# A new order of work inside the token mixer of a two-layer trunk

### What is the reference?

```python
def _layer(x, mod, s0, rotate, ...):
    sh1, sc1, ga1, sh2, sc2, ga2 = jnp.split(mod, 6, axis=-1)
    h = _rms_norm(x, g_norm1) * (1.0 + sc1) + sh1
    proj = h @ w_in
    a, uv, p, r = jnp.split(proj, [2 * GROUP_W, 4 * GROUP_W, 5 * GROUP_W], axis=-1)
    ya = _conformer_conv(a, ...)      # a1 * sigmoid(a2), 31 taps, layer norm (mean, variance), silu, @ pw
    yb = _chunk_gmlp(uv, ...)         # u * (ws @ v per chunk of 128)
    yc = _multiscale_pool(p, ...)     # windows of 2, 4, 8, 16
    yd, s_new = _retention(r, ...)    # q, k rotated; att = (q k^T) * mask; o = att v + (q s) * q_dec
                                      # s = s * s_dec + (k * k_dec)^T v; norm of o (mean, variance); silu(g) * o
    x = x + ga1 * (jnp.concatenate([ya, yb, yc, yd], axis=-1) @ w_out)
    h = _rms_norm(x, g_norm2) * (1.0 + sc2) + sh2
    gt, up = jnp.split(h @ w_ffn_in, 2, axis=-1)
    x = x + ga2 * ((jax.nn.silu(gt) * up) @ w_ffn_out)
    return x, s_new
```

### What was edited?

Four things move, and no arithmetic is added or taken away. The last rotary product of the heads goes behind the first pool projection, and the four key transposes go one by one behind the first four groups of the values. In the eight chunks, the gate projections (`pe_sg`) go to chunks 1, 3, 5 and 6, the phases of the second conv tile to chunk 1, and the means, variances and modulation products to other chunks; ScalarE and VectorE follow in the same order, and ScalarE copies the first tile's phases ahead of the states. Retention's variances of the first half and means of the second half use the three-bank ring `big` in place of `solo`. One modulation product goes from the third to the second place of the gated branch, the first one that is made for layer 1 within layer 0's feed-forward goes from step 11 to step 12, and ScalarE does the squares of the second norm's second half in another order.

```diff
@@ -21,6 +21,7 @@
 MODS = [(l, cc) for l in range(DEPTH) for cc in FIRST_MODS + tuple(range(4, 12))]
+FFN_MODS_AT = (12, 15, 19, 23, 27, 31, 35)
 H1_AT = (3, 0)
...
@@ -349,6 +350,9 @@
+        o_mean_ring = (solo, big)
+        o_var_ring = (big, solo)
+
...
@@ -476,25 +480,26 @@
                     pe_mod(e, l, 4 + (u - 10) // 3)
-            pe_rope(e, l, 15)
...
-
-        def pe_key_transpose(e, l):
-            e.wait_ge(duo.by_act.sem, duo.by_act.at('rope', l, 15))
-            for h in range(4):
-                pT = turn.take(e, 'tp', l, h).bitcast(BF16)
-                if h == 0:
-                    e.wait_ge(sb_in.sem, sb_in.at())
-                for c in range(8):
-                    cs = slice(c * 128, (c + 1) * 128)
-                    ins = e.transpose(out=pT[:, cs], in_=QK[:, 0, h, cs], identity=ident)
-                ins.then_inc(turn.full.mark('tp', l, h), 1)
+                    if (ti, half) == (0, 0):
+                        pe_rope(e, l, 15)
+
+        def pe_key_transpose(e, l, h):
+            if h == 0:
+                e.wait_ge(duo.by_act.sem, duo.by_act.at('rope', l, 15))
+                e.wait_ge(sb_in.sem, sb_in.at())
+            pT = turn.take(e, 'tp', l, h).bitcast(BF16)
+            for c in range(8):
+                cs = slice(c * 128, (c + 1) * 128)
+                ins = e.transpose(out=pT[:, cs], in_=QK[:, 0, h, cs], identity=ident)
+            ins.then_inc(turn.full.mark('tp', l, h), 1)
...
@@ -504,6 +509,8 @@
                 ins.then_inc(big.full.mark('vv', l, c), 1)
+                if c < 4:
+                    pe_key_transpose(e, l, c)
...
@@ -603,13 +610,15 @@
             e.wait_ge(turn.by_act.sem, turn.by_act.at('o', l, ti, half))
-            psM = solo.take(e, 'o_mean', l, ti, half)
-            e.matmul(psM[:], lhsT=hbd[:], rhs=ob[:, ti, half, :], start=True, stop=True).then_inc(solo.full.mark('o_mean', l, ti, half), 1)
+            ring = o_mean_ring[half]
+            psM = ring.take(e, 'o_mean', l, ti, half)
+            e.matmul(psM[:], lhsT=hbd[:], rhs=ob[:, ti, half, :], start=True, stop=True).then_inc(ring.full.mark('o_mean', l, ti, half), 1)
...
             e.wait_ge(o_sq.sem, o_sq.at(l, ti, half))
-            psV = solo.take(e, 'o_var', l, ti, half)
-            e.matmul(psV[:], lhsT=hbd[:], rhs=ob[:, ti, half, :], start=True, stop=True).then_inc(solo.full.mark('o_var', l, ti, half), 1)
+            ring = o_var_ring[half]
+            psV = ring.take(e, 'o_var', l, ti, half)
+            e.matmul(psV[:], lhsT=hbd[:], rhs=ob[:, ti, half, :], start=True, stop=True).then_inc(ring.full.mark('o_var', l, ti, half), 1)
...
@@ -640,37 +649,33 @@
             for c in range(8):
-                if c < 4:
-                    pe_taps(e, l, c // 2, c % 2 * 2)
-                    if c == 0:
-                        pe_phases(e, l, 1)
-                elif c == 4:
+                if c == 1:
+                    pe_phases(e, l, 1)
+                    pe_sg(e, l, 0, 0)
+                elif c == 5:
                     pe_mod(e, l, late[0])
-                elif c == 5:
                     pe_sg(e, l, 0, 1)
...
                 elif c == 6:
+                    pe_sg(e, l, 1, 1)
                     pe_o_mean(e, l, 1, 0)
-                elif c == 7:
-                    pe_sg(e, l, 1, 1)
-                    pe_c_var(e, l, 0)
+                if c < 4:
+                    pe_taps(e, l, c // 2, c % 2 * 2)
                 if c < 7:
...
                     pe_taps(e, l, c // 2, c % 2 * 2 + 1)
-                    if c % 2:
-                        pe_sg(e, l, c // 2, 0)
+                    if c == 3:
+                        pe_sg(e, l, 1, 0)
                 elif c == 4:
                     pe_c_mean(e, l, 0)
-                elif c == 6:
+                elif c == 7:
+                    pe_c_var(e, l, 0)
                     pe_mod(e, l, late[1])
-                    pe_c_mean(e, l, 1)
-                elif c == 7:
                     pe_o_var(e, l, 0, 0)
+                    pe_o_var(e, l, 1, 0)
                 pe_read_out(e, l, c)
-                if c == 7:
-                    pe_o_var(e, l, 1, 0)
-                    pe_mod(e, l, late[2])
+            pe_c_mean(e, l, 1)
...
@@ -697,21 +702,22 @@
             branch(0, 0)
+            pe_mod(e, l, late[2])
             branch(1, 0)
...
             branch(0, 1)
+            pe_o_mean(e, l, 0, 1)
             pe_pw(e, l, 0, 0)
...
             pe_pm(e, l, 1, 0)
+            branch(1, 1)
+            pe_o_mean(e, l, 1, 1)
             pe_pw(e, l, 0, 1)
-            branch(1, 1)
-            pe_o_mean(e, l, 0, 1)
             pe_pm(e, l, 0, 1)
...
                 pe_mod(e, l, cc)
-            pe_o_mean(e, l, 1, 1)
...
@@ -751,8 +757,8 @@
                     pe_mod(e, l, 11)
-                elif l == 0 and n in range(11, 39, 4):
-                    pe_mod(e, 1, FFN_MODS[n // 4 - 2])
+                elif l == 0 and n in FFN_MODS_AT:
+                    pe_mod(e, 1, FFN_MODS[FFN_MODS_AT.index(n)])
             for half in range(2):
...
@@ -885,12 +890,12 @@
                     big.by_act.mark('a2', l, ti, half), 1)
+                if n == 2:
+                    act_phases(e, l, 0)
                 i = 1 + 2 * n
...
                     act_state(e, l, i + 1)
-                if n == 2:
-                    act_phases(e, l, 0)
...
@@ -977,24 +984,24 @@
             act_c_sq(e, l, 0)
+            act_c_bf(e, l, 1)
             act_sg(e, l, 0, 1)
-            act_c_bf(e, l, 1)
             act_o_sq(e, l, 0, 0)
+            act_sg(e, l, 1, 1)
             act_o_sq(e, l, 1, 0)
...
             act_c_silu(e, l, 0)
-            act_sg(e, l, 1, 1)
             act_o_out(e, l, 0, 1)
...
             act_pm(e, l, 1, 0)
+            act_o_sq(e, l, 0, 1)
             act_pw(e, l, 0, 1)
-            act_o_sq(e, l, 0, 1)
+            act_o_sq(e, l, 1, 1)
             act_pm(e, l, 0, 1)
             act_pm(e, l, 1, 1)
-            act_o_sq(e, l, 1, 1)
             act_roots(e, l, 1)
...
@@ -1007,6 +1014,9 @@
                 act_shift(e, l, 1, 0, kt)
+                if kt in (0, 1, 3, 4):
+                    act_sq(e, l, 1, 1, (0, 1, None, 2, 3)[kt])
+            for kt in range(4, 8):
                 act_sq(e, l, 1, 1, kt)
...
@@ -1235,6 +1246,8 @@
                 e.wait_ge(mask_done.sem, mask_done.at(l, 'seg'))
+            elif c == 1:
+                e.wait_ge(big.by_dve.sem, big.by_dve.at('a1', l, 1, 1))
             for d in range(2):
...
@@ -1244,39 +1257,37 @@
                 dve_masks(e, l, c)
-                if c == 1:
+                if c == 2:
                     dve_edges(e, l, 1)
-                elif c == 2:
                     dve_pool_diff(e, l, 1)
                 elif c == 4:
+                    dve_pool_diff(e, l, 0)
+                elif c == 5:
+                    dve_c_mean(e, l, 0)
                     dve_mod_fin(e, l, late[0])
-                    dve_c_mean(e, l, 0)
-                elif c == 5:
+                elif c == 6:
                     dve_o_mean(e, l, 0, 0)
-                elif c == 6:
                     dve_o_mean(e, l, 1, 0)
-                elif c == 7:
-                    dve_mod_fin(e, l, late[1])
+            dve_mod_fin(e, l, late[1])
             dve_c_mean(e, l, 1)
-            dve_pool_diff(e, l, 0)
         def dve_gated(e, l):
-            dve_mod_fin(e, l, LATE_MODS[l][2])
             for ti in range(2):
...
             dve_o_norm(e, l, 0)
-            for ti in range(2):
-                dve_u(e, l, ti, 0)
+            dve_u(e, l, 0, 0)
+            dve_mod_fin(e, l, LATE_MODS[l][2])
+            dve_u(e, l, 1, 0)
             dve_ret_out(e, l, 0)
...
             dve_u(e, l, 0, 1)
+            dve_o_mean(e, l, 0, 1)
             dve_u(e, l, 1, 1)
-            dve_o_mean(e, l, 0, 1)
+            dve_o_mean(e, l, 1, 1)
             for cc in LATE_MODS[l][3:]:
                 dve_mod_fin(e, l, cc)
-            dve_o_mean(e, l, 1, 1)
...
```

More of the change, by code:

```diff
@@ L777, in tensor @@
                 pe_pool_proj(e, l)
-                pe_key_transpose(e, l)
                 pe_values(e, l)
@@ L923, in act_o_sq @@
         def act_o_sq(e, l, ti, half):
-            e.wait_ge(solo.by_dve.sem, solo.by_dve.at('o_mean', l, ti, half))
+            e.wait_ge(o_mean_ring[half].by_dve.sem, o_mean_ring[half].by_dve.at('o_mean', l, ti, half))
             e.activation(out=ob[:, ti, half, :], in_=o_sb[:, ti, half, :], func=AF.Square).then_inc(o_sq.mark(l, ti, half), 1)
@@ L935, in act_roots @@
                 solo.by_act.mark('c_var', l, half), 1)
+            ring = o_var_ring[half]
             for ti in range(2):
[L937 to L940, removed]
+                e.wait_ge(ring.full.sem, ring.full.at('o_var', l, ti, half))
+                e.activation(out=rso[:, ti, :], in_=ring.of('o_var', l, ti, half)[:], func=AF.Ln, bias=EPS, scale=1.0).then_inc(
+                    ring.by_act.mark('o_var', l, ti, half), 1)
```

(17 more changed lines are left out.)

### What does the profiler show before the change?

The page is one execution under the profiler, slowest core; times in us unless marked ns, Lnnn a source line. Parts: engine busy times, 40 slices in busy tenths (PEclk is TensorE's granted clock), DMA queues, the critical chain, the costliest instruction groups (busy, mean ns, idle before and its releaser), DMA issues.

```text
span 869.5 us, 14190 instructions; the slowest of 8 cores (859.9 to 869.5 us)
## 1 busy us (share of the span) xinstructions
PE 777.9 (89%) x5184; PEld 358.4 (41%) x5184; DVE 351.7 (40%) x577; ACT 305.9 (35%) x525; POOL 109.0 (13%) x140
## 2 busy tenths in 40 slices
PE   1159999789999999999999989888999999999994
PEld 0123444444444444444444444543444444444441
DVE  3246375566721222221146565485642112211234
ACT  4245335576721111131134226476741111111211
POOL 2010170210000100001110051210001000001100
PEclk9998999999999999999999999999999999999998
DMA  9988796797759998669999262677268543329993
GB/s 195 165 211 132 102 141 96 104 152 143 105 77 161 144 146 145 99 106 153 150 149 149 41 112 50 124 123 121 43 103 135 108 73 73 67 35 148 152 188 139
DMA packets 33538, 105.68 MB, mean 122 GB/s; under 512 B 2240, under 2 KB 2752, under 8 KB 33216
## 3 DMA queue, kind: packets, MB, share of 16 engines
q0 software_dynamic: 27712, 92.22, 67.5%
q1 hardware_dynamic: 5760, 12.55, 4.4%
HBM read 191.72 MB, written 5.24 MB: 227 GB/s over the span
## 4 chain that ended last, share of the span: by engine, by line
PE 79%; DMA 7%; ACT 6%; issue 4%; DVE 3%; POOL 0%; SPq 0%; DVEq 0%; ACTq 0%; POOLq 0%
PE ps L453 46%; PE ps L763 17%; PE ps L728 4%; DMA wring<-w_rk 4%; PE ps L505 3%; PE ps L576 2%; DMA wring<-w_ada 2%; DMA xT_sb<-xT 2%; ACT sqb L803 1%; PE ps L434 1%; ACT hT L821 1%; PE ps L442 1%; PE ps L460 1%; PE ps L461 1%; PE ps L599 1%
## 5 line engine op out<-in xcount | busy, mean ns | idle before, releaser
L453 PE MATMUL ps<-hT,wring 128*128 128x512 bf16 x1984 | 448.0, 383 | 14.3 <-DMA wring<-w_rk 9.6
L453 PEld LDWEIGHTS ps<-hT,wring 128*128 128x128 bf16 x1984 | 192.3, 98 | 251.9 <-issue 30.3
L1312 DVE TENSOR_TENSOR arena<-ps,arena 128x512 bf16<-128x512 f32 x88 | 60.8, 691 | 229.3 <-PE ps L453 228.5
L763 PE MATMUL ps<-arena,wring 128*128 128x512 bf16 x704 | 152.6, 379 | 0.0
L1019 ACT ACTIVATE arena<-ps 128x512 f32<-128x512 f32 x88 | 52.6, 597 | 239.3 <-PE ps L453 239.3
L763 PEld LDWEIGHTS ps<-arena,wring 128*128 128x128 bf16 x704 | 68.9, 98 | 83.1
L1302 DVE SCALAR_TENSOR_TENSOR xT_sb<-ps,mod,xT_sb 128x512 f32<-128x512 f32 x64 | 48.0, 749 | 129.0 <-PE ps L763 109.9
L803 ACT ACTIVATE sqb<-xT_sb 128x512 bf16<-128x512 f32 x80 | 47.6, 622 | 118.5 <-DVE xT_sb L1302 110.4
L728 PE MATMUL ps<-yTm,wring 128*128 128x512 bf16 x256 | 57.9, 379 | 0.7 <-issue 0.7
L821 ACT ACTIVATE hT<-ntmp,mod 128x512 bf16<-128x512 f32 x64 | 43.3, 711 | 27.9 <-DVE ntmp L1091 27.6
L1387 POOL DMA_DIRECT2D wring<-w_ffi x22 | 15.7, 715 | 284.4 <-PE ps L434 216.8
(11 more groups left out here) (136 smaller groups left out, 540.2 us busy)
## 6 DMA issues: line engine op xcount, KB each, us to landing
wring<-w_ada POOLq DMA_DIRECT2D x24, 1024.0 KB, 16.2
wring<-w_ffi POOLq DMA_DIRECT2D x22, 1024.0 KB, 11.1
wring<-w_ffo POOLq DMA_DIRECT2D x32, 704.0 KB, 8.3
wring<-w_dg POOLq DMA_DIRECT2D x4, 1088.0 KB, 13.8
xT_sb<-xT SPq DMA_DIRECT2D x16, 256.0 KB, 12.9
wring<-w_wo POOLq DMA_DIRECT2D x4, 1024.0 KB, 12.8
yT<-xT_sb SPq DMA_DIRECT2D x16, 256.0 KB, 4.2
wring<-w_rk POOLq DMA_DIRECT2D x2, 1024.0 KB, 20.9
```

The source lines that it names most:

```text
L453: ins = e.matmul(pst[:], lhsT=wv_kt(kt), rhs=hT[:, kt, HS[half]], start=(kt == 0), stop=(kt == 7))
L763: ins = e.matmul(pst[:], lhsT=wv[:, j, :], rhs=act[:, j, HS[half]], start=(j == 0), stop=(j == 21))
L1312: e.tensor_tensor(out=act[:, j, HS[half]], in0=big.of('Up', l, j, half)[:], in1=sgt[:, n % 2, :], op=ALU.mult).then_inc(big.by_dve.mark('U ...
```

### What were the times without the change?

| What | us |
|---|---|
| Time, median of 3 executions | 871.48 (870.26 to 871.79) |
| The profiled execution's own time | 871.06 |
| Its span on the slowest core (core 5) | 869.5 |
| Spans of the 8 cores | 859.9 to 869.5 |
| TensorE matmul busy over the span | 777.9 (89%) |
| VectorE busy, ScalarE busy | 351.7 (40%), 305.9 (35%) |

### What was predicted before the run?

TensorE was taken to bound the kernel, 777.9 of 869.5 us busy, so only its idle time could be won. Terms 0.5 + 7 + 1.7 = 9.2 us, less about 1 us for new waits, gave 863.3 us, range 857.5 to 869.0.

### Faster or slower?

The kernel now needs 1.3% less time.

The changed kernel takes 0.9873 of the time before, with a 95% interval of 0.9853 to 0.9894: it is faster, by 1.3%. Its two undisturbed executions took 860.33 and 858.0 us, beside a median of 870.87 us before (in its two others the cores of one die ran at a lower granted clock, and they are left out). 0.9873 of 871 us is 860 us, so 11 us are gone, against a forecast of 8.2 us. The mean of the 8 cores' spans fell by 12.2 us, from 864.6 to 852.3 us.

What follows compares the result with a forecast made beforehand.

Steps and rivals of the forecast that it cites:

- Keys and last rotary product: In the mixer's heads: waits of 2.8 us a layer go, a new wait of about 2.5 us leaves 0 to 0.5 us.
- Chunks and gated branch: In the mixer: half of TensorE's 7.6 us idle time goes, 3.5 us a layer, 7 us in both.
- Modulation product of step 12: Modulation product at step 11 waits 1.8 us for its weights; a step later they are there: 1.7 us gained.
- The squares' new order: Second norm's second half: ScalarE's sum, which sets that half's statistics, stays the same: 0 gained.
- New waits: Whole kernel: about 1 us taken off the summed gain of 9.2 us for waits the change brings.

### Why was the prediction right, and why one step of it was wrong?

The forecast was 863.3 us, 8.2 us less than before, in a range of 857.5 to 869.0. The changed kernel took 0.9873 of the time before, or 860 us: the direction and the range held, and the gain was larger, at 11 us. That the number came so near is in part luck: the move of the keys gave some 6 us more than its term, and the new waits took 2 us more than theirs.

The main cause of the gain is that most of TensorE's waits inside the mixer went, in two parts of about the same size. With the key transposes and the last rotary product moved alone, the kernel took 0.9934 of the time (5.7 us less); with everything else alone, 0.9929 (6.2 us less).

**Keys and last rotary product: the step that failed.** TensorE's waits for the scaled keys and the rotary inputs, 2.8 us a layer, should go. I forecast that 0 to 0.5 us of it remain, because VectorE's four query scalings, 10.30 us before, would begin 4 us later and make TensorE wait about 2.5 us for the retention states. The late start was right: the last key was scaled 4 us later. Wrong was that the 10.30 us would keep. Each scaling took a median of 2.95 us only because GpSimd's pool additions ran beside it; behind them it takes 1.26 us, and the four take 5.6 to 6.2 us. The move of the key transposes shifted the scalings out of the additions, and that paid for the later start. Shown by experiment: with GpSimd's additions held back until they lay beside the scalings again, the four took 10.00 us, TensorE waited 2.3 us for the states in layer 1, 2.7 us in layer 0, and the kernel went from 0.9873 to 0.9935 of the time before, some 5 us. That is no faster than the kernel without the move of the keys (0.9929). So the wait that I forecast at 2.5 us, and a gain of about nothing, are what the move brings when the scalings keep their length. With their shorter length it gave 3.2 to 3.3 us a layer in place of at most 0.5.

**Chunks and gated branch: right.** I took half of TensorE's idle time there, 3.5 us a layer. Layer 1's stretch from the first scores to the output projection went from 50.1 to 46.2 us, 3.9 us. Layer 0's went from 49.8 to 47.8 us, with 2.2 us of a new wait in it that is told below, so 4.2 us without it. Which of the moved pieces gave how much was not run piece by piece; the trace shows that the waits for the conv copy (1.0 us), for masks (1.7 us before, 0.3 us after) and for the single bank are gone or shorter, while the wait for a modulation transpose stays at 1.0 us. ScalarE's phase copies, done ahead of the states, gave another 0.8 us ahead of the first scores.

**Modulation product of step 12: right in kind, smaller in size.** I forecast 1.7 us from core 5, where it waited 1.8 us for its weights. That was the slowest core: three others waited 1.0 to 1.2 us, four not at all, and afterwards none. The stretch from the output projection to the next layer's heads became 1.0 us shorter in the mean of the cores.

**The squares' new order: right, next to nothing.** I forecast 0. On core 5 TensorE's wait of 1.2 us for the first feed-forward inputs in layer 1 went, and waits of 1.3 us for the squares' statistics stand in its place. From the last product of layer 1's output projection to the end the shortest of the cores took 245.3 us before and 245.5 us after; this piece was not run alone.

**New waits: 1 us forecast, undersized.** In layer 0 the output projection now waits 0.5 to 4.5 us for its weights, 2.2 us in the mean of the cores. Where it waited longest the granted clock fell to 0.50, so that the projection took 33.8 us in place of 31.1; in the mean it took 0.9 us more. The two make 3.1 us. Two things meet: TensorE arrives earlier, and the first late modulation product, which frees the slots for two other transfers ahead of the projection's weights, comes a chunk later, so that the three are in the queue at once. With this product alone put back to chunk 4, the projection's first weights landed 9.7 us after their issue in place of 18.4 (core 1), the wait was gone on all cores and the projection took 31.0 us; the kernel took 0.9848 of the time before, not clearly less than the changed one's 0.9873, and that order has a new wait of 2.0 us for a PSUM bank in layer 0 and, on six cores, a mean granted clock of 0.92 from 158 to 180 us.

### What carries over to other kernels?

A duration read from a trace holds for the company in which the instruction ran. Before it is carried to another place in a schedule, look at its minimum and median over all its occurrences (here 1.26 and 2.95 us) and at what the other engines do beside it; a VectorE instruction with two SBUF inputs beside long GpSimd additions is the case to look for. And a stage that becomes faster arrives earlier at its next weights: look at what frees the slot for that transfer, and whether the change has moved it too.

### What was not expected of the hardware?

- Four VectorE multiplications of 128x1024 bf16 with both inputs in SBUF took 5.67 us when only the first began within a large GpSimd addition and 10.0 to 10.3 us beside GpSimd additions of 128x1024 to 128x1084 in f32; single ones took from 1.26 to 3.37 us. Each of the slow ones ended 1.1 us after the end of the addition that was under way when it began. The same-sized multiplication with one input in PSUM stayed at 1.2 us beside such additions.
- The slowing is mutual: the GpSimd additions of 1060 and 1024 columns took 2.76 and 3.15 us beside the multiplications, and 1.96 and 2.36 us when clear of them but for the last 1 us. Small ones of 64x32 took 1.04 to 1.22 us beside the multiplications.
- One stall of 4.5 us of TensorE cost 2.7 us more afterwards, since the granted clock was at the 1.2 GHz level (0.50) for about 5 us once work began again. After stalls of 0.5 to 1.7 us on four other cores the whole projection took its usual 30.9 to 31.1 us.
